# The sum of an expert's two result halves: by GpSimd from copies that ScalarE makes, in place of VectorE from the accumulation bank

## The chip, the cores and the metric

The kernel runs on one core of a Trainium2 chip. The core has five engines that each run their own queue of instructions in order and meet only at semaphores: TensorE (PE in the profile, with its weight loads as PEld), VectorE (DVE), ScalarE (ACT), GpSimd (POOL) and SyncE (SP, which here only issues DMAs). The metric is device time in microseconds. The kernel before took 1299.65 us (median of three runs, 1297.51 to 1302.85).

## The reference, cut to what matters

One layer of an encoder: conditioning, a combined projection, retention and forgetting attention, an output projection, a norm, and then a mixture of experts over 320 tokens (256 of a prompt, 64 of a sample). Each token goes to two of 32 experts. The part that the change touches is this:

```python
def expert_block(args):
    e, t, g = args
    a, u = jnp.split(h[t] @ w_e_in[e], 2, axis=-1)
    return ((jax.nn.silu(a) * u) @ w_e_out[e]) * g[:, None]
```

Here `h[t]` are the rows of the tokens of expert `e`, `w_e_in[e]` is 1024 x 1024 and `w_e_out[e]` is 512 x 1024, all in 32-bit floats. The rows that the experts give are added up per token, and a last norm follows.

## The kernel before, in words

The projections up to the router take the first 700 us or so. Then come the **items**: one per expert, each with up to 64 tokens (here 32 items). All products are made from split numbers: ScalarE copies a weight tile of 128 x 2048 from `w_raw` into `w_hi` (rounded, `item_hi`), and VectorE subtracts to get the rest, `w_lo` (`item_lo`). The tokens' rows are split in the same way, and their two parts stand side by side as the 128 columns of the stationary operand. So a product leaves 128 rows in the accumulation banks: rows 0 to 63 hold the sum for the high part of the tokens, rows 64 to 127 that for the low part. The two halves have to be added; this is the sum of the title.

For a result of the second product (`y`, 64 x 1024, in banks 2 and 3) this was done in two steps: ScalarE copies the low half out of the bank into `yLo` (`y_low`, L986), and VectorE adds the high half, read from the bank, to it and writes `ySb` (`y_sum`, L1590). GpSimd then scatters the 64 rows of `ySb` to a scratch in DRAM by an indirect DMA (`scatter_item`, L747) and, once per item, gathers the rows of the next tokens (`gather_item`, L741). In the last items the same is done in a loop with indices read at run time (`next_gather`, `store_item`).

Nothing plans the order: each engine's program is written out by hand as a loop over items, software-pipelined. In the turn of item e TensorE makes products 0 and 1 of item e, transposes the hidden rows of item e-1 (`hidden_T`, L1983), makes products 2 and 3 of item e, transposes the next tokens (L1957), and makes the second product of item e-1 (split product 4 and the plain one, L1976). ScalarE in the same turn: `item_hi` 0, `silu`, `item_hi` 1, `y_low` of item e-2, `item_hi` 2, `hidden_high`, `item_hi` 3 and 4, `au_low`, `x_high`. VectorE: `item_lo` 0, `hidden`, `item_lo` 1, `y_sum` of item e-2, `item_lo` 2, `hidden_low`, `item_lo` 3 and 4, `au_sum`, `x_low`. SyncE issues six weight DMAs of 1 MB per item, each as soon as its buffer is free.

The semaphores around the change: `y_lo` counts ScalarE's copies, `y_drained` the sums, `y_written` the landed scatters (16 each). Three engines wait for them: TensorE before it overwrites banks 2 and 3, GpSimd before it scatters, and whoever makes the sum before it overwrites `ySb`.

Of the kernel before, what the change touches and what calls it, by code (L numbers as in the profile page):

```python
# [8 lines left out]
F32 = mybir.dt.float32  # L9
# [4 lines left out]
ALU = mybir.AluOpType  # L14
ACT = mybir.ActivationFunctionType
# [6 lines left out]
P = 128  # L22
# [9 lines left out]
SLOTS = 64  # L32
# [71 lines left out]
def build_layer(nc, i, o, scratch):  # L104
# [26 lines left out]
    def at(name, shape, dt, offset):  # L131
        size = int(np.prod(shape[1:])) * (2 if dt == BF16 else 4)
        assert PH + offset + size <= END, (name, PH, offset, size)
        return nc.alloc_sbuf_tensor_at(name, shape, dt, offset=PH + offset)
# [86 lines left out]
    def rt(name, shape, dt=F32):  # L221
        t = at(name, shape, dt, ro["n"])
        ro["n"] += (int(np.prod(shape[1:])) * (2 if dt == BF16 else 4) + 31) // 32 * 32
        assert ro["n"] <= 32768
        return t
# [32 lines left out]
    item = rt("choice_item", [P, 3, 2])  # L258
# [26 lines left out]
    hdT = at("hiddenT", [P, 4, 2 * SLOTS], F32R, 45056)  # L285
    yLo = at("y_low", [SLOTS, 2, 512], F32, 47104)
    ySb = at("y_item", [SLOTS, 2, 512], F32, 51200)

    yg = at("y_choice", [P, 3, 2, D], F32, 57344)
    g2p = at("g2_prompt", [P, D], F32, 81920)  # L290
# [4 lines left out]
    banks = ctx.enter_context(nc.psum_tensor("banks", [P, 8, 512], F32))  # L295
    bank = [banks[:, b, :] for b in range(8)]

    def sem(name):
        return ctx.enter_context(nc.semaphore(name))

    raw_landed = [sem(f"raw_landed{s}") for s in range(NRAW)]
    hi_done, lo_done, used = sem("hi_done"), sem("lo_done"), sem("stream_used")
# [30 lines left out]
    h_tr, hh_hi, hh_split, y_lo, y_drained, y_written, fills_done = (  # L333
        sem(n) for n in ("hidden_transposed", "hidden_hi", "hidden_split", "y_low_copied", "y_drained", "y_written", "fills_done"))
# [127 lines left out]
    def sub(e, j):  # L462

        return E0 + 6 * (e - 1) + j
# [103 lines left out]
    def _(pool):  # L568
# [168 lines left out]
        def gather_item(e):  # L737

            if e:
                pool.wait_ge(x_trans, e)  # L740
            nc.gpsimd.indirect_dma_start(xg[:], None, h2d[:, :], bass.IndirectOffsetOnAxis(ap=idx[:, e:e + 1], axis=0),  # L741
                                         bounds_check=T - 1, oob_is_err=False).then_inc(x_landed, 16)

        def scatter_item(e):

            pool.wait_ge(y_drained, e + 1)
            nc.gpsimd.indirect_dma_start(yd[:, :], bass.IndirectOffsetOnAxis(ap=row[:, e:e + 1], axis=0),  # L747
                                         ySb[:].rearrange("p a b -> p (a b)"), None,
                                         bounds_check=2 * T - 1, oob_is_err=False).then_inc(y_written, 16)

        gather_item(0)

        def hold(place=0):

            nc.gpsimd.tensor_tensor(turn[:, place:place + 1], ident[0:1, 0:1], ident[0:1, 0:1], ALU.mult)
# [8 lines left out]
            nc.gpsimd.indirect_dma_start(xg[:], None, h2d[:, :], bass.IndirectOffsetOnAxis(ap=idx1[:, 0:1], axis=0),  # L764
                                         bounds_check=T - 1, oob_is_err=False).then_inc(x_landed, 16)

        def store_item(e):

            pool.wait_ge(y_written, 16 * e)
            nc.gpsimd.tensor_copy(row1[:], row[:, bass.ds(e, 1)]).then_inc(row_cp, 1)  # L770
            pool.wait_ge(row_cp, e + 3 - STATIC)
            pool.wait_ge(y_drained, e + 1)
            hold(1)
            nc.gpsimd.indirect_dma_start(yd[:, :], bass.IndirectOffsetOnAxis(ap=row1[:, 0:1], axis=0),
                                         ySb[:].rearrange("p a b -> p (a b)"), None,
                                         bounds_check=2 * T - 1, oob_is_err=False).then_inc(y_written, 16)
# [9 lines left out]
        n_items = NE + pool.value_load(nit[0:1, 0:1], min_val=0, max_val=EXTRA - 1)  # L786

        for t in range(3):
# [2 lines left out]
            st.settle()  # L791
            st(nc.gpsimd.tensor_tensor(x1[0:rows, t, :], x1[0:rows, t, :], l1b[0:rows, :], ALU.add), x1_ready)
        gather_item(3)
        scatter_item(0)
        for e in range(3, STATIC):
            gather_item(e + 1)
            scatter_item(e - 2)
        with pool.Fori(STATIC, n_items) as e:
            next_gather(e)
            store_item(e - 2)  # L800
        store_item(n_items - 2)
        store_item(n_items - 1)


    TS = [("ret", 0), ("fox", 1), ("mix", 2)]
# [2 lines left out]
    def _(act):  # L808
# [160 lines left out]
        def item_hi(e, j):  # L969
            act.wait_ge(raw_landed[j], 16 * (E0 // NRAW + e))  # L970
            act.wait_ge(used, E0 + j - NSPL + 1 if isinstance(e, int) and e == 1 else split_free(e, j))
            ss = SPLIT_SLOT[j]
            nc.scalar.activation(whi[ss][:], raw[j][:], ACT.Copy).then_inc(hi_done, 1)  # L973

        def x_high(e):

            act.wait_ge(x_trans, e + 1)
            nc.scalar.activation(xT[:, :, 0:SLOTS], bank[4][:, :].rearrange("p (k c) -> p k c", k=KD), ACT.Copy).then_inc(x_hi, 1)

        def silu(e):  # L980
            act.wait_ge(au_drained, e + 1)
            nc.scalar.activation(aA[:], auS[:, 0, :], ACT.Silu).then_inc(silu_ok, 1)

        def y_low(e, end_sub):
            act.wait_ge(used, end_sub + 1)
            nc.scalar.activation(yLo[:], banks[SLOTS:P, 2:4, :], ACT.Copy).then_inc(y_lo, 1)  # L986

        def hidden_high(e):
            act.wait_ge(h_tr, e + 1)
            nc.scalar.activation(hdT[:, :, 0:SLOTS], bank[5][:, 0:4 * SLOTS].rearrange("p (k c) -> p k c", k=4), ACT.Copy).then_inc(hh_hi, 1)  # L990

        def au_low(after):
            act.wait_ge(used, after + 1)
            nc.scalar.activation(auLo[:], banks[SLOTS:P, 0:2, :], ACT.Copy).then_inc(au_lo, 1)  # L994
# [4 lines left out]
        au_low(N0 + 3)  # L999
        x_high(1)  # L1000

        def item(e, second):
            item_hi(e, 0)
            silu(e - 1)
            item_hi(e, 1)
            if second:
                y_low(e - 2, sub(e - 1, 5))
            item_hi(e, 2)
            hidden_high(e - 1)
            item_hi(e, 3)  # L1010
            item_hi(e, 4)
            au_low(sub(e, 3))
            x_high(e + 1)

        item(1, False)
        act.wait_ge(nit_ready, 1)
        n_items = NE + act.value_load(nit[0:1, 0:1], min_val=0, max_val=EXTRA - 1)
        with act.Fori(2, n_items) as e:
            item(e, True)
        item_hi(n_items, 0)  # L1020
        silu(n_items - 1)
        item_hi(n_items, 1)
        y_low(n_items - 2, sub(n_items - 1, 5))
        hidden_high(n_items - 1)
        act.wait_ge(y_drained, n_items - 1)
        y_low(n_items - 1, sub(n_items, 1))
        def first_gate(t):
            rows = P if t < 2 else DEC
            act.wait_ge(yg_in[t], 16)
# [24 lines left out]
    def _(dve):  # L1054
# [522 lines left out]
        def hidden(e):  # L1577
            dve.wait_ge(silu_ok, e + 1)
            V.tensor_tensor(hid[:], aA[:], auS[:, 1, :], ALU.mult).then_inc(hid_ok, 1)
# [3 lines left out]
            V.tensor_tensor(hdT[:, :, SLOTS:], bank[5][:, 0:4 * SLOTS].rearrange("p (k c) -> p k c", k=4),  # L1583
                            hdT[:, :, 0:SLOTS].bitcast(F32), ALU.subtract).then_inc(hh_split, 1)

        def y_sum(e, written):
            if written:
                dve.wait_ge(y_written, e * 16)
            dve.wait_ge(y_lo, e + 1)
            V.tensor_tensor(ySb[:], banks[0:SLOTS, 2:4, :], yLo[:], ALU.add).then_inc(y_drained, 1)  # L1590

# [2 lines left out]
        au_sum(0)  # L1594
        x_low(1)

        def item_steps(e, second, third):
            item_lo(e, 0)
            hidden(e - 1)
            item_lo(e, 1)  # L1600
            if second:
                y_sum(e - 2, third)
            item_lo(e, 2)
            hidden_low(e - 1)
            item_lo(e, 3)
            item_lo(e, 4)
            au_sum(e)
            x_low(e + 1)

        item_steps(1, False, False)  # L1610
        item_steps(2, True, False)
        n_items = NE + dve.value_load(nit[0:1, 0:1], min_val=0, max_val=EXTRA - 1)
        with dve.Fori(3, n_items) as e:
            item_steps(e, True, True)
        item_lo(n_items, 0)
        hidden(n_items - 1)
        item_lo(n_items, 1)
        y_sum(n_items - 2, True)
        hidden_low(n_items - 1)
        y_sum(n_items - 1, True)  # L1620

        dve.wait_ge(tail_in, 64)
        dve.wait_ge(x1_ready, 3)
# [48 lines left out]
    def _(pe):  # L1672
# [320 lines left out]
        def item_products(e, second):  # L1993
            pe.wait_ge(x_split, e + 1)
            pe.wait_ge(au_drained, e)
            for j in range(2):
                product(split_sub(e, j), SPLIT_SLOT[j], 0, xT, 2 * j, j == 0, False)
            hidden_T(e - 1)
            for j in range(2, 4):
                product(split_sub(e, j), SPLIT_SLOT[j], 0, xT, 2 * j, False, j == 3)  # L2000
            x_transpose(e + 1)
            if second:
                pe.wait_ge(y_drained, e - 1)
            pe.wait_ge(hh_split, e)
            product(split_sub(e, 4), SPLIT_SLOT[4], 2, hdT, 0, True, False)
            product_plain(e, PLAIN, 2, hdT, 2)
# [3 lines left out]
        n_items = NE + pe.value_load(nit[0:1, 0:1], min_val=0, max_val=EXTRA - 1)  # L2010
        with pe.Fori(2, n_items) as e:
            item_products(e, True)
        hidden_T(n_items - 1)
        pe.wait_ge(y_drained, n_items - 1)
        pe.wait_ge(hh_split, n_items)
        product(split_sub(n_items, 0), SPLIT_SLOT[0], 2, hdT, 0, True, False)
        product(split_sub(n_items, 1), SPLIT_SLOT[1], 2, hdT, 2, False, True)
# [27 lines left out]
```

## Time and profile before

| | |
|---|---|
| median of three runs | 1299.65 us |
| the profiled execution's own time | 1297.03 us |
| its span in the trace | 1295.2 us |
| busy: PE, DVE, ACT, POOL | 85%, 69%, 49%, 21% |
| moved by DMA | 303.33 MB |

The span is what the trace covers, from the first to the last instruction; the 1.8 us between it and the execution's time lie outside. The busy shares are means over all stages, and the stages have different limits, so they do not say what a change in one stage is worth. For that one reads a single period of the stage: which engine waits for which instruction just before the period closes. The items run from about 710 us to 1257 us, and one turn of the loop lasts 16.4 us.

### The profile page before, as it was taken

To read this page: it belongs to the slowest core of one execution; us is meant where nothing else is said; L and a number is where in the kernel's file an instruction comes from. 1 tells how busy PE (TensorE), PEld (TensorE's weight loads), DVE (VectorE), ACT (ScalarE), POOL (GpSimd) and SP (SyncE) were. 2 spreads that over 40 slices of the span, in tenths; PEclk is the share of its full clock that TensorE was granted. 3 is DMA by queue.
4 is the path that set the end of the run, shared out by engine and by line. 5 is a ranking of instruction groups with operands and counts; after the bars stand their busy time and mean duration, and the time that the engine had idled before them with its cause. 6 is when DMAs were issued, how large, how long until landed. Compare 5 with 4: busy or idle time off the path is not lost.

```text
span 1295.2 us, 13399 instructions
## 1 busy us (share of the span) xinstructions
PE 1104.2 (85%) x4460; PEld 761.4 (59%) x4460; DVE 894.2 (69%) x974; ACT 634.2 (49%) x639; POOL 267.6 (21%) x227
## 2 busy tenths in 40 slices
PE   5798899888899999999854799999999999999960
PEld 2365568566687666678644556666666666666640
DVE  3868843367464333345596699999999999999957
ACT  3654232222322222332221477777777777777732
POOL 0331940010001000000460741111111111111210
PEclk8798989988999555589785699999999999999985
DMA  9767243153725500024623589999999999999933
GB/s 321 253 238 257 94 152 130 48 169 104 272 73 137 205 0 0 0 98 162 213 68 109 190 336 389 389 393 393 395 395 393 397 391 396 394 390 400 397 110 116
DMA packets 102661, 303.33 MB, mean 234 GB/s; under 512 B 10740, under 2 KB 10788, under 8 KB 102118
## 3 DMA queue, kind: packets, MB, share of 16 engines
q1 hardware_dynamic: 92888, 282.75, 58.6%
q0 software_dynamic: 9744, 20.19, 5.2%
q8 instruction: 18, 0.29, 0.1%
q14 instruction: 11, 0.09, 0.0%
HBM read 299.97 MB, written 14.73 MB: 243 GB/s over the span
## 4 chain that ended last, share of the span: by engine, by line
PE 59%; DVE 18%; DMA 7%; ACT 7%; issue 5%; POOL 4%; SPq 0%; ACTq 0%; POOLq 0%; DVEq 0%
PE banks L1968 9%; PE banks L1976 7%; PE banks L1964 7%; PE banks L1694 6%; PE banks L1700 6%; DVE w_lo L1566 6%; ACT w_hi L973 5%; PE banks L1696 4%; DMA w_raw<-in_w_in 3%; DVE w_lo L1061 3%; PE banks L1727 2%; PE banks L1957 2%; ACT w_hi L816 2%; PE banks L1983 1%; DMA w_raw<-in_w_ada 1%
## 5 line engine op out<-in xcount | busy, mean ns | idle before, releaser
L1566 DVE TENSOR_TENSOR w_lo<-w_raw,w_hi 128x2048 fp32r<-128x2048 f32 x157 | 361.3, 2318 | 36.8 <-ACT w_hi L973 36.8
L973 ACT ACTIVATE w_hi<-w_raw 128x2048 fp32r<-128x2048 f32 x157 | 295.5, 1903 | 0.2 <-issue 0.2
L1061 DVE TENSOR_TENSOR w_lo<-w_raw,w_hi 128x2048 fp32r<-128x2048 f32 x72 | 173.2, 2423 | 137.8 <-ACT w_hi L816 137.7
L816 ACT ACTIVATE w_hi<-w_raw 128x2048 fp32r<-128x2048 f32 x72 | 136.5, 1910 | 210.5 <-PE banks L1700 94.7
L1968 PE MATMUL banks<-w_lo,xT_item 128*128 128x512 f32 x512 | 150.5, 416 | 45.2 <-DVE w_lo L1566 45.2
L1964 PE MATMUL banks<-w_hi,xT_item 128*128 128x512 f32 x512 | 158.9, 433 | 4.2 <-ACT w_hi L973 2.8
L1694 PE MATMUL banks<-w_hi,h_hi 128*128 128x512 f32 x384 | 142.2, 411 | 13.1 <-ACT w_hi L816 12.6
L1968 PEld LDWEIGHTS banks<-w_lo,xT_item 128*128 128x128 f32 x512 | 93.5, 193 | 91.3 <-DVE w_lo L1566 73.1
L1964 PEld LDWEIGHTS banks<-w_hi,xT_item 128*128 128x128 f32 x512 | 96.0, 193 | 39.1 <-issue 14.3
L1976 PE MATMUL banks<-w_raw,hiddenT 128*128 128x512 f32 x248 | 111.4, 592 | 0.0
L1700 PE MATMUL banks<-w_lo,h_hi 128*128 128x512 f32 x384 | 108.2, 404 | 2.4 <-DVE w_lo L1061 2.4
L747 POOL DMA_INDIRECT scratch_y<-y_item,slot_row x29 | 62.8, 2166 | 229.2 <-DVE y_item L1590 212.5
L1696 PE MATMUL banks<-w_hi,h_lo 128*128 128x512 f32 x256 | 105.2, 411 | 0.0
L1694 PEld LDWEIGHTS banks<-w_hi,h_hi 128*128 128x128 f32 x384 | 75.1, 196 | 34.0 <-ACT w_hi L816 14.9
L1700 PEld LDWEIGHTS banks<-w_lo,h_hi 128*128 128x128 f32 x384 | 73.6, 193 | 22.3 <-DVE w_lo L1061 4.6
L1976 PEld LDWEIGHTS banks<-w_raw,hiddenT 128*128 128x128 f32 x248 | 47.0, 189 | 47.3 <-issue 44.5
L741 POOL DMA_INDIRECT x_item<-scratch_h,slot_token x32 | 32.3, 1009 | 183.1 <-PE banks L1957 153.9
L994 ACT ACTIVATE au_low<-banks 64x1024 f32<-64x1024 f32 x32 | 32.8, 1024 | 62.2 <-PE banks L1968 62.2
L1696 PEld LDWEIGHTS banks<-w_hi,h_lo 128*128 128x128 f32 x256 | 50.9, 199 | 11.9
L1717 PE MATMUL banks<-w_lo,c_parts 128*64 128x512 f32 x96 | 34.1, 488 | 15.6 <-DVE w_lo L1061 15.2
L986 ACT ACTIVATE y_low<-banks 64x1024 f32<-64x1024 f32 x32 | 32.8, 1024 | 26.4 <-PE banks L1976 17.3
L1575 DVE TENSOR_TENSOR au_sum<-banks,au_low 64x1024 f32<-64x1024 f32 x32 | 38.9, 1216 | 7.7 <-ACT au_low L994 5.2
(438 smaller groups left out, 1579.3 us busy)
## 6 DMA issues: line engine op xcount, KB each, us to landing
w_raw<-in_w_e_in SPq DMA_DIRECT2D x128, 1024.0 KB, 7.3
w_raw<-in_w_e_out SPq DMA_DIRECT2D x64, 1024.0 KB, 6.0
w_raw<-in_w_in SPq DMA_DIRECT2D x32, 1024.0 KB, 9.0
w_raw<-in_w_ada SPq DMA_DIRECT2D x24, 1024.0 KB, 7.2
bias_rows<-in_b_in SPq DMA_DIRECT2D x16, 256.0 KB, 4.8
w_raw<-in_w_ret_proj SPq DMA_DIRECT2D x4, 1024.0 KB, 17.2
w_raw<-in_w_fox_proj SPq DMA_DIRECT2D x4, 1024.0 KB, 18.8
w_raw<-in_w_o SPq DMA_DIRECT2D x4, 1024.0 KB, 5.1
```

The costliest lines, as they stand in the source:

```text
L747: nc.gpsimd.indirect_dma_start(yd[:, :], bass.IndirectOffsetOnAxis(ap=row[:, e:e + 1], axis=0), ySb[:].rearrange("p a b -> p (a b)"), None ...
L816: nc.scalar.activation(whi[n % NSPL][:], raw[n % NRAW][:], ACT.Copy).then_inc(hi_done, 1)
L973: nc.scalar.activation(whi[ss][:], raw[j][:], ACT.Copy).then_inc(hi_done, 1)
L1061: V.tensor_tensor(wlo[n % NSPL][:], raw[n % NRAW][:], whi[n % NSPL][:].bitcast(F32), ALU.subtract).then_inc(lo_done, 1)
L1566: V.tensor_tensor(wlo[ss][:], raw[j][:], whi[ss][:].bitcast(F32), ALU.subtract).then_inc(lo_done, 1)
L1575: V.tensor_tensor(auS[:], banks[0:SLOTS, 0:2, :], auLo[:], ALU.add).then_inc(au_drained, 1)
L1694: mm(b[:, :], H[:, k, cols], whi[n % NSPL][:, kk, :], start=(k == 0), stop=False)
L1696: mm(b[:, :], L[:, k, cols], whi[n % NSPL][:, kk, :], start=False, stop=False)
L1700: last = mm(b[:, :], H[:, 4 * s + kk, cols], wlo[n % NSPL][:, kk, :], start=False, stop=(s == 1 and kk == 3))
L1964: mm(bank[b0 + half], X[:, k0 + kk, :], whi[ss][:, 2 * kk + half, :], start=(first and kk == 0), stop=False)
L1968: last = mm(bank[b0 + half], X[:, k0 + kk, :], wlo[ss][:, 2 * kk + half, :], start=False, stop=(final and kk == 1))
L1976: last = mm(bank[b0 + half], X[:, k0 + kk, :].bitcast(F32), raw[rs][:, 2 * kk + half, :], start=False, stop=(kk == 1))
```

## The change

ScalarE now copies both halves out of the banks, the low one into `yLo` and the high one into a new tile `yHi`, one after the other (`y_halves`); only the second copy counts up `y_lo`. Before the pair it waits for the sum of the item before (`y_drained`), since that sum still reads the two tiles. GpSimd adds `yHi` and `yLo` into `ySb` (`sum_item`) and then scatters as before. VectorE's sum goes from its loop; it keeps the sum of the very last item, which is still made from the bank. TensorE waits for the copies (`y_lo`) instead of the sum before it overwrites banks 2 and 3. The first turn with a sum is written out ahead of ScalarE's loop; of VectorE's two written-out turns one goes.

```diff
+    yHi = at("y_high", [SLOTS, 2, 512], F32, 55296)
...
+        def sum_item(e):
+
+            pool.wait_ge(y_lo, e + 1)
+            nc.gpsimd.tensor_tensor(ySb[:], yHi[:], yLo[:], ALU.add).then_inc(y_drained, 1)
+
...
-        def store_item(e):
+        def store_item(e, summed=True):
...
+            if summed:
+                sum_item(e)
...
         gather_item(3)
+        sum_item(0)
         scatter_item(0)
         for e in range(3, STATIC):
             gather_item(e + 1)
+            pool.wait_ge(y_written, 16 * (e - 2))
+            sum_item(e - 2)
             scatter_item(e - 2)
...
-        def y_low(e, end_sub):
+        def y_halves(e, end_sub, first):
+
+            act.wait_ge(used, end_sub + 1)
+            if not first:
+                act.wait_ge(y_drained, e)
+            nc.scalar.activation(yLo[:], banks[SLOTS:P, 2:4, :], ACT.Copy)
+            nc.scalar.activation(yHi[:], banks[0:SLOTS, 2:4, :], ACT.Copy).then_inc(y_lo, 1)
...
             if second:
-                y_low(e - 2, sub(e - 1, 5))
+                y_halves(e - 2, sub(e - 1, 5), first)
...
-        y_low(n_items - 2, sub(n_items - 1, 5))
+        y_halves(n_items - 2, sub(n_items - 1, 5), False)
...
             item_lo(e, 1)
-            if second:
-                y_sum(e - 2, third)
             item_lo(e, 2)
...
         item_lo(n_items, 1)
-        y_sum(n_items - 2, True)
         hidden_low(n_items - 1)
-        y_sum(n_items - 1, True)
+        y_sum(n_items - 1)
...
             if second:
-                pe.wait_ge(y_drained, e - 1)
+                pe.wait_ge(y_lo, e - 1)
```

VectorE's queue in the loop over items, before. The `w_lo` rows are `item_lo` 0 to 3 (L1566), the `hidden` row makes the hidden rows, `y_item` is the sum:

```order
L1566 TENSOR_TENSOR w_lo_58<-w_raw_49,w_hi_55 128x2048 [waits hi_done]
L1579 TENSOR_TENSOR hidden<-a_silu,au_sum 64x512 [waits silu_done]
L1565 REGISTER_ALU
L1566 TENSOR_TENSOR w_lo_59<-w_raw_50,w_hi_56 128x2048 [waits hi_done]
L1588 ISA
L1590 TENSOR_TENSOR y_item<-banks,y_low 64x1024 [waits y_low_copied,y_written]
L1565 REGISTER_ALU
L1566 TENSOR_TENSOR w_lo_60<-w_raw_51,w_hi_57 128x2048 [waits hi_done]
L1583 TENSOR_TENSOR hiddenT<-banks,hiddenT 128x4x64 [waits hidden_hi]
L1565 REGISTER_ALU
L1566 TENSOR_TENSOR w_lo_58<-w_raw_52,w_hi_55 128x2048 [waits hi_done]
```

The same place of the changed kernel:

```order
L1587 TENSOR_TENSOR w_lo_58<-w_raw_49,w_hi_55 128x2048 [waits hi_done]
L1600 TENSOR_TENSOR hidden<-a_silu,au_sum 64x512 [waits silu_done]
L1586 REGISTER_ALU
L1587 TENSOR_TENSOR w_lo_59<-w_raw_50,w_hi_56 128x2048 [waits hi_done]
L1586 REGISTER_ALU
L1587 TENSOR_TENSOR w_lo_60<-w_raw_51,w_hi_57 128x2048 [waits hi_done]
L1604 TENSOR_TENSOR hiddenT<-banks,hiddenT 128x4x64 [waits hidden_hi]
L1586 REGISTER_ALU
L1587 TENSOR_TENSOR w_lo_58<-w_raw_52,w_hi_55 128x2048 [waits hi_done]
```

The sum is gone from between `item_lo` 1 and `item_lo` 2; the rest stands as it stood.

ScalarE's queue at the same place of the changed kernel, from `silu` to `hidden_high` (before, the `y_high` row was not there and the `y_low` row waited for `stream_used` alone):

```order
L993 ACTIVATE a_silu<-au_sum 64x512 [waits au_drained]
L982 REGISTER_ALU [waits raw_landed1]
L984 ACTIVATE w_hi_56<-w_raw_50 128x2048 [waits stream_used]
L997 REGISTER_ALU
L1000 ACTIVATE y_low<-banks 64x1024 [waits y_drained,stream_used]
L1001 ACTIVATE y_high<-banks 64x1024
L982 REGISTER_ALU [waits raw_landed2]
L984 ACTIVATE w_hi_57<-w_raw_51 128x2048 [waits stream_used]
L1010 ACTIVATE hiddenT<-banks 128x4x64 [waits hidden_transposed]
```

So `item_hi` 2 and `hidden_high` now stand behind two copies instead of one.

GpSimd's queue in two turns of the part written out, in the changed kernel (before, the `y_item` rows were not there):

```order
L742 DMA x_item<-scratch_h,slot_token 64x1024 [waits x_transposed]
L755 TENSOR_TENSOR y_item<-y_high,y_low 64x1024 [waits y_low_copied,y_written]
L748 DMA scratch_y<-y_item,slot_row 640x1024 [waits y_drained]
L742 DMA x_item<-scratch_h,slot_token 64x1024 [waits x_transposed]
L755 TENSOR_TENSOR y_item<-y_high,y_low 64x1024 [waits y_low_copied,y_written]
L748 DMA scratch_y<-y_item,slot_row 640x1024 [waits y_drained]
```

The sum has moved in between the gather and the scatter of each turn.

## Rows read from the trace of the kernel before

**Rows 1.** Windows: length, busy us and count per engine, PE clock, DMA share, GB/s

```profile
756.00:1232.00 476.00, 436.96 (x1803) 288.51 (x1803) 438.03 (x292) 364.12 (x291) 91.11 (x62) 1.00 1.02 394
```

**Rows 2.** Chain that ended last, one turn: start us, us, what

```profile
958.64 1.20 PE banks L1968 x4
...
970.73 1.91 ACT w_hi L973
...
972.67 2.30 DVE w_lo L1566
...
975.02 1.20 PE banks L1968 x4
```

**Rows 3.** Timeline of VectorE, same turn: start, us, line, operation [idle before]

```profile
966.17 2.27 DVE L1566 TENSOR_TENSOR w_lo<-w_raw,w_hi 128x2048 fp32r<-128x2048 f32 x1
968.37 1.21 DVE L1590 TENSOR_TENSOR y_item<-banks,y_low 64x1024 f32<-64x1024 f32 x1
969.51 2.27 DVE L1566 TENSOR_TENSOR w_lo<-w_raw,w_hi 128x2048 fp32r<-128x2048 f32 x1
971.71 0.41 DVE L1583 TENSOR_TENSOR hiddenT<-banks,hiddenT 128x256 fp32r<-128x256 f32 x1
972.67 4.49 DVE L1566 TENSOR_TENSOR w_lo<-w_raw,w_hi 128x2048 fp32r<-128x2048 f32 x2 [0.56 <-ACT w_hi L973]
```

**Rows 4.** Timeline of ScalarE, same turn

```profile
966.17 1.02 ACT L986 ACTIVATE y_low<-banks 64x1024 f32<-64x1024 f32 x1 [0.53 <-PE banks L1976]
967.10 1.90 ACT L973 ACTIVATE w_hi<-w_raw 128x2048 fp32r<-128x2048 f32 x1
970.45 0.39 ACT L990 ACTIVATE hiddenT<-banks 128x256 fp32r<-128x256 f32 x1 [1.44 <-PE banks L1983]
```

**Rows 5.** Groups of the page: busy, mean ns | idle before

```profile
L973 ACT ACTIVATE w_hi<-w_raw 128x2048 fp32r<-128x2048 f32 x157 | 295.5, 1903 | 0.2 <-issue 0.2
```

**Rows 6.** Timeline of GpSimd, first turns of the items, where it multiplies and adds

```profile
725.52 2.39 POOL L790 TENSOR_TENSOR x<-x,ln_w 128x1024 f32<-128x1024 f32 x1
...
746.41 4.33 POOL L792 TENSOR_TENSOR x<-x,ln_b 64x1024 f32<-64x1024 f32 x1
750.88 2.85 POOL L741 DMA_INDIRECT x_item<-scratch_h,slot_token  x1
```

**Rows 7.** Timeline of VectorE in the same stretch

```profile
726.46 3.60 DVE L1566 TENSOR_TENSOR w_lo<-w_raw,w_hi 128x2048 fp32r<-128x2048 f32 x1 [0.61 <-ACT w_hi L973]
...
740.37 8.11 DVE L1566 TENSOR_TENSOR w_lo<-w_raw,w_hi 128x2048 fp32r<-128x2048 f32 x2 [1.37 <-ACT w_hi L973]
...
750.13 2.75 DVE L1566 TENSOR_TENSOR w_lo<-w_raw,w_hi 128x2048 fp32r<-128x2048 f32 x1
752.81 0.68 DVE L1579 TENSOR_TENSOR hidden<-a_silu,au_sum 64x512 f32<-64x512 f32 x1
```

**Rows 8.** Groups of GpSimd by shape: busy, mean ns | idle before

```profile
L591 POOL TENSOR_TENSOR rot_tmp<-ret_qk,pack 64x512 f32<-64x512 f32 x1 | 1.3, 1298 | 0.0
```

**Rows 9.** Timeline of GpSimd and VectorE: the scatter, and a releaser in the last turns

```profile
970.38 2.20 POOL L747 DMA_INDIRECT scratch_y<-y_item,slot_row  x1 [8.03 <-DVE y_item L1590]
...
1230.45 1.21 DVE L1590 TENSOR_TENSOR y_item<-banks,y_low 64x1024 f32<-64x1024 f32 x1
...
1231.74 2.17 POOL L755 TENSOR_TENSOR turn<-pack 1x1 f32<-1x1 f32 x1 [6.97 <-DVE y_item L1590]
```

**Rows 10.** DMA issues: KB each, median us to landing

```profile
scratch_y<-y_item,slot_row POOLq DMA_INDIRECT x29, 7.4
```

**Rows 11.** Timeline of the end of the items, all engines

```profile
1244.63 2.28 DVE L1566 TENSOR_TENSOR w_lo<-w_raw,w_hi 128x2048 fp32r<-128x2048 f32 x1
...
1245.68 0.38 ACT L990 ACTIVATE hiddenT<-banks 128x256 fp32r<-128x256 f32 x1
1246.83 1.21 DVE L1590 TENSOR_TENSOR y_item<-banks,y_low 64x1024 f32<-64x1024 f32 x1
...
1248.61 2.07 PE L1964 MATMUL banks<-w_hi,hiddenT 128*128 128x512 f32 x4 [3.23 <-DVE hiddenT L1583]
```

More of the change, by code:

```diff
@@ L801, in _ @@
         store_item(n_items - 2)
-        store_item(n_items - 1)
+        store_item(n_items - 1, False)
     TS = [("ret", 0), ("fox", 1), ("mix", 2)]
@@ L982, in silu, with y_low @@
             nc.scalar.activation(aA[:], auS[:, 0, :], ACT.Silu).then_inc(silu_ok, 1)
-        def y_low(e, end_sub):
+        def y_halves(e, end_sub, first):
[4 more added lines that the diff above has]
+            nc.scalar.activation(yHi[:], banks[0:SLOTS, 2:4, :], ACT.Copy).then_inc(y_lo, 1)
+        def y_low(end_sub):
             act.wait_ge(used, end_sub + 1)
@@ L1000, in _, with item @@
         x_high(1)
-        def item(e, second):
+        def item(e, second, first=False):
             item_hi(e, 0)
@@ L1015, in _ @@
         item(1, False)
+        item(2, True, True)
         act.wait_ge(nit_ready, 1)
         n_items = NE + act.value_load(nit[0:1, 0:1], min_val=0, max_val=EXTRA - 1)
-        with act.Fori(2, n_items) as e:
+        with act.Fori(3, n_items) as e:
             item(e, True)
@@ L1022, in _ @@
         item_hi(n_items, 1)
-        y_low(n_items - 2, sub(n_items - 1, 5))
+        y_halves(n_items - 2, sub(n_items - 1, 5), False)
         hidden_high(n_items - 1)
         act.wait_ge(y_drained, n_items - 1)
-        y_low(n_items - 1, sub(n_items, 1))
+        y_low(sub(n_items, 1))
         def first_gate(t):
@@ L1584, in hidden_low, with y_sum @@
                             hdT[:, :, 0:SLOTS].bitcast(F32), ALU.subtract).then_inc(hh_split, 1)
-        def y_sum(e, written):
-            if written:
-                dve.wait_ge(y_written, e * 16)
+        def y_sum(e):
+            dve.wait_ge(y_written, e * 16)
             dve.wait_ge(y_lo, e + 1)
@@ L1595, in _, with item_steps @@
         x_low(1)
-        def item_steps(e, second, third):
+        def item_steps(e):
             item_lo(e, 0)
@@ L1608, in item_steps @@
             x_low(e + 1)
-        item_steps(1, False, False)
-        item_steps(2, True, False)
+        item_steps(1)
         n_items = NE + dve.value_load(nit[0:1, 0:1], min_val=0, max_val=EXTRA - 1)
-        with dve.Fori(3, n_items) as e:
-            item_steps(e, True, True)
+        with dve.Fori(2, n_items) as e:
+            item_steps(e)
         item_lo(n_items, 0)
@@ L2013, in _ @@
         hidden_T(n_items - 1)
-        pe.wait_ge(y_drained, n_items - 1)
+        pe.wait_ge(y_lo, n_items - 1)
         pe.wait_ge(hh_split, n_items)
```

## The prediction

> **What bounds the kernel now.** I read the windows first, to cut the items out of the whole, then the chain that ended last inside one turn, and then the timelines of the engines around the place that is changed. From 756 to 1232 us the loop over items runs undisturbed: PE is busy 437 and DVE 438 of 476 us, ACT 364, POOL 91, and the granted clock is 1.00, the 2.4 GHz level [rows 1]. Two engines at 92% do not tell which one sets the turn; the chain does. It goes through PE from product 3 of one item (958.64) to the transposition of the hidden rows, which releases ACT's `hidden_high` at 970.45 [rows 4]; behind that stands `item_hi` 3 at 970.73, then DVE (`item_lo` 3 at 972.67), and back to PE for the low half of product 3 (975.02) [rows 2]. From 958.64 to 975.02 is the turn: 16.38 us. DVE's sum is not in this chain. After it come `item_lo` 2 and `hidden_low`, and then DVE sits idle 0.56 us until ACT has made `item_hi` 3 [rows 3]. ACT waited 1.44 us for the transposition [rows 4]. The weights are not what is waited for: before its 157 `item_hi` ACT was idle 0.2 us in all [rows 5].
>
> So the turn has one number that matters here, the slack of DVE ahead of `item_lo` 3. Back-to-back instructions of DVE start 0.06 to 0.08 us before the row of the one ahead ends (966.17 + 2.27 = 968.44, next start 968.37 [rows 3]); take 0.07. `hidden_low` ends at 971.71 + 0.41 = 972.12, so `item_lo` 3 could have started at 972.05 and started at 972.67. The slack is 0.62 us. What delays `item_lo` 2 by less costs nothing, and every microsecond beyond it lengthens each turn.
>
> **What the change removes.** DVE's sum, 1.21 us [rows 3]. Alone this is worth nothing in the loop: it makes the idle time ahead of `item_lo` 3 longer, since ACT, released by PE, is late next.
>
> **What it adds on ACT.** One more copy of 64 x 1024 from the bank, which I take to cost what `y_low` does: 1.02 us, 0.93 until the next instruction starts (966.17 to 967.10) [rows 4]. `item_hi` 2 starts at 968.03 instead of 967.10 and ends at 969.93; the 1.44 us of idle time ahead of `hidden_high` shrink to 0.5, and `item_hi` 3 stays at 970.73. The new wait for `y_drained` asks for a sum made a turn ago. For DVE, `item_lo` 2 becomes ready at about 969.97 in place of 969.51: 0.46, still inside the slack.
>
> **What it adds on GpSimd, and what that does to DVE.** The high copy ends at 967.10 + 1.02 = 968.12. In the last turns GpSimd took up a two-operand instruction (`turn`) 0.08 us after its releaser: DVE's sum ended at 1230.45 + 1.21 = 1231.66, and the row of `turn` starts at 1231.74 [rows 9]. So it asks for the sum at 968.20. Now the trace shows what GpSimd additions and DVE subtractions do to each other when both read two operands from SBUF. POOL's multiplication at 725.52 took 2.39 us with nobody in its way. DVE's `w_lo` at 726.46 then took 3.60 instead of 2.28: it stood still until the multiplication was nearly over (726.46 + 3.60 - 2.28 = 727.78, and the multiplication's row ends at 727.91). The addition at 746.41 is on 64 partitions, as the new sum is, and shows the other direction: it took 4.33, waiting for a `w_lo` that ended at 740.37 + 8.11 = 748.48, and ended at 750.74, 2.26 later; the `w_lo` at 750.13 then took 2.75 and so went on at 750.60 [rows 6, 7]. Two numbers follow: a GpSimd sum of 1024 elements per partition ends 2.26 us after the DVE instruction that it waited for, and DVE goes on 0.14 before its row ends. (`turn`, a single element, took 2.17 beside the `w_lo` that followed the sum: the same wait.)
>
> Put into the turn: at 968.20 DVE is in `item_lo` 1, which ends at 968.44 [rows 3]. The sum waits for that, runs, and ends at 968.44 + 2.26 = 970.70. `item_lo` 2, ready at 969.97, goes on at 970.56, which is 1.05 later than the 969.51 of before. Of this 0.62 is slack; 0.43 us remain in every turn. `item_lo` 3 starts at 973.10, PE's product 3 and all that follows the same 0.43 later. Product 2's low half waits too (for `item_lo` 2 until 972.83), but ends by 974.1, ahead of product 3's at 975.4.
>
> The Trainium skill weighs this more heavily. "SBUF — State Buffer", section "Who interferes with whom", says that a VectorE instruction with two SBUF inputs and a GpSimd instruction that reads SBUF exclude each other, and that the second to issue blocks for the whole instruction of the first. By that the sum would hold VectorE for its full row, until 968.44 + 2.39 = 970.83, and each turn would cost 0.70 us, the 30 turns 21, and the time would be 1320. The rows above agree on the exclusion, but show 0.27 us less of it per sum; I go by the rows.
>
> **Scatter and gather.** The scatter moves behind the sum. At 970.38 it took 2.20 us and ended 0.80 after the `w_lo` beside it (971.78) [rows 9, 3]; behind the sum it will wait for `item_lo` 2 in the same way, until 972.83 + 0.80 = 973.6. It does not block DVE: while the gather at 750.88 ran to 753.73, `hidden` began at 752.81 and took its usual 0.68 [rows 6, 7]. It lands 7.4 - 2.2 = 5.2 us after that [rows 10], at about 979, and the next sum needs `ySb` at 985. The gather is asked for at about 978, when POOL has long been free. TensorE's wait for the copies in place of the sum is met earlier than before; it was not waited for.
>
> **The end.** In the last turn PE waits 3.23 us for `hidden_low`, and DVE's sum, from 1246.83, stands straight ahead of that [rows 11]. Without it `hidden_low` waits for ACT, whose `hidden_high` comes 0.93 later than 1245.68, and for `item_lo` 1, which ends at 1244.63 + 2.28 = 1246.91; it starts at about 1246.95, where it started as the sum ended (1248.0), and PE gains 1.0 us. The GpSimd sum there ends at 1249.2 and its scatter is written before the last sum needs it.
>
> **The sum.** The sums of the turns of item 2 to 31 are 30; 30 x 0.43 = 12.9, less 1.0 at the end: 11.9 us. On the profiled execution's 1297.03 that is 1308.9; this execution lies 2.6 below the median of the runs shown, and on the median it is 1311.5. I predict 1311.
>
> The bounds of what no row shows, the place of the sum in the turn: below, it hits DVE for no more than the slack, and 0 remains; above, it starts as late as the scatter did, 0.80 us after its releaser (969.58 to 970.38 [rows 3, 9]) instead of 0.08. Then it runs from 968.92 to 971.31 unhindered, `item_lo` 2 starts at 971.17, 1.66 late, and a turn costs 1.04: 31 us. I take the low delay, because the row at 1231.74 is the same kind of instruction, and the scatter's is not.
>
> **Rivals.**
>
> *Hidden in the slack, not slower.* If the sum on 64 partitions took about 1.3 us, as a GpSimd row of 64 x 512 did (1.30 [rows 8]), it would end near 969.8, before ACT is ready at 969.97, the delay would be 0.46, and the turn would not move: 1.0 us off at the end, 1298.7. It decides at a sum that ends by 970.27 (969.51 + 0.62 + 0.14), 1.83 us after `item_lo` 1. Against it: the row on 64 partitions with 1024 elements took its 2.26 [rows 6].
>
> *VectorE is the bound.* It is busy 92% of the stage; if that set the turn, taking 1.21 us from it would shorten each turn by up to that, 36 us in 30, at most to 1263. The Trainium skill, "Perfetto Trace Analysis", section "Optimizing Scalar/DVE Operations", has it that moving work from a saturated VectorE to ScalarE or GpSimd may make sense, and adds that the port shared with GpSimd may take the gain away. Against this rival stand the 0.56 us of idle time in each turn and the chain without the sum [rows 2, 3].
>
> *The sum comes late or hits twice.* Started 0.8 late, as above, 1330; the same if the sum and the scatter together also held up `item_lo` 3.
>
> **How the numbers follow.** Forecast, a turn longer by 0.25 to 0.75 us (1306 to 1321): 0.70. Late sum, 1321 to 1331: 0.11. Hidden in the slack, 1297 to 1302: 0.16. VectorE the bound: 0.03. 0.5% is 6.5 us, about what a measurement of this kernel can tell from no change; the first two cases lie beyond it, so slower 0.81, same 0.16, faster 0.03. The range from 1301 to 1325 takes the forecast, the nearer half of the late case and the edge of the hidden one.
>
> **What would show it.** Right: one more GpSimd row per turn, `y_item`, of about 2.5 us that starts near the end of `item_lo` 1; the `w_lo` behind it at about 2.85 us instead of 2.27, the other four unchanged; no idle time of DVE ahead of `item_lo` 3; the scatter starting later; turns of 16.8 us. Wrong: a `w_lo` of 2.27 beside the sum (no exclusion), a sum that starts after `item_lo` 1 has ended, ACT late ahead of `hidden_high`, or PE's clock below 1.00 in the loop because its gaps grow.

## The result and the profile after

The changed kernel took 1315.38 us (median of five runs, 1308.94 to 1316.66) against 1299.70 us: a ratio of 1.0103, 95% interval 1.0078 to 1.0128. It is slower by 15.7 us; the forecast was 11.3 on the median, 1311.

The windows of the changed kernel (columns as in [rows 1]) show the loop over items, then one turn in the middle of it:

```profile
756.00:1240.00 484.00, 433.40 (x1769) 288.25 (x1770) 413.50 (x259) 386.11 (x314) 156.69 (x89) 0.99 1.00 380
985.00:1002.00 17.00, 15.56 (x62) 10.87 (x61) 13.75 (x10) 12.83 (x12) 5.22 (x3) 0.90 1.00 381
```

DVE is busy 85% where it was 92%, so it did give work away, and the loop is longer all the same. The timeline of VectorE over one turn answers to [rows 3] (start, us, line, operation, idle before):

```profile
968.83 2.28 DVE L1587 TENSOR_TENSOR w_lo<-w_raw,w_hi 128x2048 fp32r<-128x2048 f32 x1
972.73 2.86 DVE L1587 TENSOR_TENSOR w_lo<-w_raw,w_hi 128x2048 fp32r<-128x2048 f32 x1 [1.62 <-ACT w_hi L984]
975.51 0.41 DVE L1604 TENSOR_TENSOR hiddenT<-banks,hiddenT 128x256 fp32r<-128x256 f32 x1
975.84 4.48 DVE L1587 TENSOR_TENSOR w_lo<-w_raw,w_hi 128x2048 fp32r<-128x2048 f32 x2
```

That of ScalarE to [rows 4]:

```profile
968.84 1.02 ACT L1000 ACTIVATE y_low<-banks 64x1024 f32<-64x1024 f32 x1 [0.54 <-PE banks L1992]
969.88 1.02 ACT L1001 ACTIVATE y_high<-banks 64x1024 f32<-64x1024 f32 x1
970.80 1.90 ACT L984 ACTIVATE w_hi<-w_raw 128x2048 fp32r<-128x2048 f32 x1
973.11 0.39 ACT L1010 ACTIVATE hiddenT<-banks 128x256 fp32r<-128x256 f32 x1 [0.42 <-PE banks L1999]
```

And GpSimd's, with the sum that is new and the scatter of [rows 9] behind it:

```profile
971.05 2.39 POOL L755 TENSOR_TENSOR y_item<-y_high,y_low 64x1024 f32<-64x1024 f32 x1 [6.03 <-ACT y_high L1001]
974.23 2.16 POOL L748 DMA_INDIRECT scratch_y<-y_item,slot_row  x1 [0.80 <-POOL y_item L755]
```

Read them together. `item_lo` 2 is ready at 972.73, as its row starts, but takes 2.86 us instead of the 2.28 of `item_lo` 1: it stands still for 0.58 us, beside a GpSimd sum that runs until 973.44. Then `hidden_low` and `item_lo` 3 follow without idle time, where 0.56 us stood before. ACT still has 0.42 us to spare ahead of `hidden_high`. No wait on a semaphore names the cause; only the longer row does. The chain that ended last in this turn shows it the same way (start us, us, what):

```profile
969.88 1.02 ACT y_high L1001
970.89 1.81 ACT w_hi L984
...
972.73 0.86 DVE w_lo L1587
973.59 1.76 issue
...
975.51 0.41 DVE hiddenT L1604
975.92 2.21 DVE w_lo L1587
978.13 0.04 issue
978.17 1.19 PE banks L1984 x4
```

It no longer runs through the transposition and `item_hi` 3 as in [rows 2] but through the second copy, `item_hi` 2 and the held-up `item_lo` 2.

Turns, taken from one `au_low` of ScalarE to the next, last 16.86 us instead of 16.38. Four in the second half last 17.7. In those TensorE runs behind its 1.44 us wait at the lower clock; in the second stretch above, which holds most of one such turn, the granted clock is 0.90. Its timeline there:

```profile
989.86 1.20 PE L1980 MATMUL banks<-w_hi,xT_item 128*128 128x512 f32 x4
992.50 2.08 PE L1984 MATMUL banks<-w_lo,xT_item 128*128 128x512 f32 x4 [1.44 <-DVE w_lo L1587]
994.38 1.80 PE L1980 MATMUL banks<-w_hi,xT_item 128*128 128x512 f32 x4
996.01 1.09 PE L1984 MATMUL banks<-w_lo,xT_item 128*128 128x512 f32 x4
```

Four matmuls took 2.08 and 1.80 us there (the 1.2 GHz level), where they take 1.2 and 1.1 in the other turns. The profiled executions add up so: from the first to the last `au_low` 515.35 us before and 534.91 after, +19.6; from there to the end 56.9 and 54.6, -2.3; up to the first `au_low`, before anything that was changed, 723.0 and 717.6, -5.4. The profiled difference of 11.9 us is thus close to the forecast by chance: from the first `au_low` on the difference is 17.3, and that of the medians, 15.7, is near it.

### The profile page after: what moved, and what is told of

The parts are those of the page before. It is cut to its first block, busy times and chain, and to the rows that moved or that the text cites. A ratio compares the mean times of both kernels' runs of the same rounds, so it can differ in the third digit from the quotient of the medians.

```text
span 1307.1 us, 13431 instructions
## 1 busy us (share of the span) xinstructions
PE 1105.5 (85%) x4460; PEld 764.2 (58%) x4460; DVE 876.2 (67%) x943; ACT 665.6 (51%) x670; POOL 337.5 (26%) x258
## 4 chain that ended last, share of the span: by engine, by line
PE 52%; DVE 20%; ACT 9%; issue 9%; DMA 6%; POOL 4%; SPq 0%; DVEq 0%; POOLq 0%; ACTq 0%
PE banks L1992 8%; DVE w_lo L1587 8%; PE banks L1710 6%; PE banks L1716 6%; PE banks L1984 6%; ACT w_hi L984 4%; PE banks L1712 4%; PE banks L1980 3%; DMA w_raw<-in_w_in 3%; ACT y_high L1001 2%; DVE w_lo L1082 2%; PE banks L1973 2%; PE banks L1743 2%; ACT w_hi L827 1%; DMA w_raw<-in_w_ada 1%
## 5 line engine op out<-in xcount | busy, mean ns | idle before, releaser
L1587 DVE TENSOR_TENSOR w_lo<-w_raw,w_hi 128x2048 fp32r<-128x2048 f32 x157 | 378.4, 2425 | 70.3 <-ACT w_hi L984 70.3
L1082 DVE TENSOR_TENSOR w_lo<-w_raw,w_hi 128x2048 fp32r<-128x2048 f32 x72 | 173.5, 2428 | 136.3 <-ACT w_hi L827 136.2
L1984 PE MATMUL banks<-w_lo,xT_item 128*128 128x512 f32 x512 | 153.2, 423 | 58.4 <-DVE w_lo L1587 58.4
L755 POOL TENSOR_TENSOR y_item<-y_high,y_low 64x1024 f32<-64x1024 f32 x31 | 74.1, 2389 | 185.0 <-ACT y_high L1001 185.0
L748 POOL DMA_INDIRECT scratch_y<-y_item,slot_row x29 | 61.4, 2116 | 24.3 <-POOL y_item L755 22.1
L1730 PE MATMUL banks<-w_hi,c_parts 128*64 128x512 f32 x96 | 32.6, 471 | 12.9 <-ACT w_hi L827 12.9
```

Source lines behind the costliest of these rows:

```text
L755: nc.gpsimd.tensor_tensor(ySb[:], yHi[:], yLo[:], ALU.add).then_inc(y_drained, 1)
L1082: V.tensor_tensor(wlo[n % NSPL][:], raw[n % NRAW][:], whi[n % NSPL][:].bitcast(F32), ALU.subtract).then_inc(lo_done, 1)
L1587: V.tensor_tensor(wlo[ss][:], raw[j][:], whi[ss][:].bitcast(F32), ALU.subtract).then_inc(lo_done, 1)
L1984: last = mm(bank[b0 + half], X[:, k0 + kk, :], wlo[ss][:, 2 * kk + half, :], start=False, stop=(final and kk == 1))
```

## The experiments

My theory: GpSimd's sum and VectorE's `w_lo`, each with two operands in SBUF, exclude each other, and the sum stands where VectorE has no slack left for it. Rivals: ScalarE's second copy; the longer way over GpSimd (scatter, buffers); any work of GpSimd at that time. The table gives the usual turn of the profiled execution, the longest `item_lo` between 790 and 1200 us, and the ratio to the kernel before:

```
                         turn us   w_lo max   ratio, 95% interval
before                   16.38     2.29       1
changed                  16.86     2.86       1.0103 [1.0078, 1.0128]
copies alone             16.37     2.29       0.9977 [0.9957, 0.9996]
memsets for the sum      16.37     2.29       0.9968 [0.9948, 0.9988]
sum twice                18.75+    4.16       a single run: 1419.6 us
half of the sum          16.37     2.29       0.9956 [0.9938, 0.9974]
7/8 of the sum           16.59     2.59       1.0036 [1.0019, 1.0052]
matmuls in the gap       16.86     2.86       1.0069 [1.0045, 1.0093]
sum moved                16.37     2.33       0.9999 [0.9981, 1.0017]
item_hi 3 ahead          16.2-16.3 2.30       0.9999 [0.9982, 1.0016]
```

**The copies alone.** To the kernel before:

```diff
-            nc.scalar.activation(yLo[:], banks[SLOTS:P, 2:4, :], ACT.Copy).then_inc(y_lo, 1)
+            nc.scalar.activation(yLo[:], banks[SLOTS:P, 2:4, :], ACT.Copy)
+            nc.scalar.activation(yHi[:], banks[0:SLOTS, 2:4, :], ACT.Copy).then_inc(y_lo, 1)
```

> The kernel before with one part of the change alone: ScalarE makes both copies and counts y_lo after the second; VectorE still makes the sum from the bank and the low copy (the high copy is not read). My theory (GpSimd's read of SBUF holds up item_lo 2): the second copy ends about 968.2, before item_lo 1 ends, so the sum starts when it did; item_lo 2 becomes ready 0.57 us later than before, inside the 0.62 us of slack: turn 16.38 us, time that of before within 0.3%. Rival (the cost of the change is ScalarE's second copy): the turn grows by 0.5 us or more, to 16.9 or 17.4.

The turn is 16.37. ScalarE's copy costs nothing; that rival falls. It does use up nearly all of the slack, since VectorE has no idle time left ahead of `item_lo` 3 (the last row, which holds `item_lo` 3 and 4):

```profile
965.64 0.42 DVE L1585 TENSOR_TENSOR hiddenT<-banks,hiddenT 128x256 fp32r<-128x256 f32 x1
966.03 4.50 DVE L1568 TENSOR_TENSOR w_lo<-w_raw,w_hi 128x2048 fp32r<-128x2048 f32 x2
```

**Writes instead of the sum.** To the changed kernel:

```diff
-            nc.gpsimd.tensor_tensor(ySb[:], yHi[:], yLo[:], ALU.add).then_inc(y_drained, 1)
+            if not isinstance(e, int):
+                hold(1)
+            nc.gpsimd.memset(yTw[:], 1.0)
+            nc.gpsimd.memset(yTx[:], 2.0)
+            nc.gpsimd.memset(ySb[:], 3.0).then_inc(y_drained, 1)
```

> The changed kernel with GpSimd's sum replaced by three memsets of 64 x 1024 (about 2.9 us, they write SBUF and read nothing; the sums of items are left out, all but the last). My theory (VectorE is held up by GpSimd's reads): no w_lo is longer than 2.29 us, turn 16.38 us, no slow turns, and so VectorE's sum, gone here, was worth nothing in the loop; time 1 to 2 us below before. Rival (any GpSimd work of that length, its writes too, excludes VectorE): w_lo 2 grows to about 3.4 us, turn about 17.4. Rival (VectorE's load is the bound): turn about 15.2.

Timeline of GpSimd and, below, the `item_lo` 2 beside it:

```profile
969.03 0.95 POOL L759 MEMSET y_spare<- 64x1024 f32 x1 [6.00 <-ACT y_high L1007]
969.92 0.95 POOL L760 MEMSET y_spare<- 64x1024 f32 x1
970.81 0.95 POOL L761 MEMSET y_item<- 64x1024 f32 x1
```

```profile
970.74 2.29 DVE L1593 TENSOR_TENSOR w_lo<-w_raw,w_hi 128x2048 fp32r<-128x2048 f32 x1 [1.62 <-ACT w_hi L990]
```

GpSimd is at work from 969.03 to 971.76, past the start of `item_lo` 2, which takes its plain 2.29 us. So it is not GpSimd's being busy, nor its writes. The turn is 16.37 without VectorE's sum, as it is with it: the 1.21 us taken from VectorE were worth nothing, and VectorE's load is not the bound.

**The sum twice.**

```diff
-            nc.gpsimd.tensor_tensor(ySb[:], yHi[:], yLo[:], ALU.add).then_inc(y_drained, 1)
+            nc.gpsimd.tensor_tensor(yTw[:], yHi[:], yLo[:], ALU.add)
+            nc.gpsimd.tensor_tensor(ySb[:], yHi[:], yLo[:], ALU.add).then_inc(y_drained, 1)
```

> The changed kernel with GpSimd's sum made twice in each turn (once into a spare tile). My theory: the second sum is held up by item_lo 2, ends 2.26 us after it, and holds up item_lo 3 as the first did item_lo 2; item_lo 3 goes on 1.87 us later than in the changed kernel, turn 18.7 us at the full clock, up to 19.6 where the clock falls in the longer gap of TensorE. Rival (the sum costs only by its place in GpSimd's queue, through the scatter and the buffers): turn within 0.2 us of 16.86.

GpSimd, then VectorE, in one turn:

```profile
960.89 2.39 POOL L757 TENSOR_TENSOR y_spare<-y_high,y_low 64x1024 f32<-64x1024 f32 x1 [7.42 <-ACT y_high L1004]
963.25 4.44 POOL L758 TENSOR_TENSOR y_item<-y_high,y_low 64x1024 f32<-64x1024 f32 x1
```

```profile
962.57 2.87 DVE L1590 TENSOR_TENSOR w_lo<-w_raw,w_hi 128x2048 fp32r<-128x2048 f32 x1 [3.09 <-ACT w_hi L987]
965.36 0.41 DVE L1607 TENSOR_TENSOR hiddenT<-banks,hiddenT 128x256 fp32r<-128x256 f32 x1
965.69 6.35 DVE L1590 TENSOR_TENSOR w_lo<-w_raw,w_hi 128x2048 fp32r<-128x2048 f32 x2
```

They take turns. The second sum stands still until `item_lo` 2 ends at 965.44 and ends 2.25 us later; `item_lo` 3 and 4 take 6.35 us instead of 4.48, so `item_lo` 3 went on 1.87 late, which is the number expected. Turns with TensorE at the full clock are 18.75 us. Most are longer, up to 22.7: TensorE's gap ahead of the low half of product 3 has grown to 2.27 us, and the clock is 0.89 over the loop. I had allowed for 19.6.

**A shorter sum.** Half of the columns, and 896 of 1024 (the rest of each row stays zero):

```diff
-            nc.gpsimd.tensor_tensor(ySb[:], yHi[:], yLo[:], ALU.add).then_inc(y_drained, 1)
+            nc.gpsimd.tensor_tensor(ySb[:, :, 0:256], yHi[:, :, 0:256], yLo[:, :, 0:256], ALU.add).then_inc(y_drained, 1)
```

> The changed kernel with GpSimd's sum cut to half of its columns (64 x 512; the other half of each row is left at zero). By GpSimd's rows of 64 x 512 the sum takes 1.30 us, so it ends 1.24 us after item_lo 1, before ScalarE has made item_hi 2. My theory: nothing is held up, w_lo 2 is 2.29 us, turn 16.37, no turns at the lower clock, time 1 to 2 us below before. Rival (any read of GpSimd beside VectorE's work costs, in proportion to its length): turn 16.6.

> The same with 896 of 1024 columns (64 x 896, 2.12 us between the rows of 512 and 1024). My theory: it ends 0.27 us sooner than the full sum, w_lo 2 is about 2.58 us instead of 2.86, turn 16.86 - 0.27 = 16.59. Rival (in proportion to its length): turn 16.8.

GpSimd's sum and the `item_lo` 2 beside it, first with half of the columns, then with 896:

```profile
969.22 1.29 POOL L755 TENSOR_TENSOR y_item<-y_high,y_low 64x512 f32<-64x512 f32 x1 [6.03 <-ACT y_high L1003]
970.90 2.29 DVE L1589 TENSOR_TENSOR w_lo<-w_raw,w_hi 128x2048 fp32r<-128x2048 f32 x1 [1.62 <-ACT w_hi L986]
```

```profile
971.15 2.11 POOL L755 TENSOR_TENSOR y_item<-y_high,y_low 64x896 f32<-64x896 f32 x1 [6.03 <-ACT y_high L1003]
972.84 2.58 DVE L1589 TENSOR_TENSOR w_lo<-w_raw,w_hi 128x2048 fp32r<-128x2048 f32 x1 [1.62 <-ACT w_hi L986]
```

The turns are 16.37 and 16.59. The cost does not go with the length: half of the sum costs nothing, and the last 0.28 us of the whole sum are 0.27 us of the turn. Carried back at that rate, the cost is nothing for a sum that ends about 1.84 us after `item_lo` 1; the rival "hidden in the slack" had its turning point at 1.83. No sum that ends just there was run. The medians with half of the sum and with the memsets lie 5.8 and 4.1 us below before, where 1 to 2 were expected; the usual turns do not show where the rest comes from.

**The gap filled.** Five matmuls more in TensorE's 1.44 us wait:

```diff
+            for q in range(extra):
+                mm(bank[6 + q % 2], X[:, k0, :], whi[ss][:, q % 4, :], start=True, stop=True)
             pe.wait_ge(lo_done, n + 1)
...
-                product(split_sub(e, j), SPLIT_SLOT[j], 0, xT, 2 * j, False, j == 3)
+                product(split_sub(e, j), SPLIT_SLOT[j], 0, xT, 2 * j, False, j == 3, 5 if j == 2 else 0)
```

> The changed kernel with five matmuls more per turn, into a bank that nothing reads, between the two halves of product 2, where TensorE waits 1.44 us for item_lo 2. In the changed kernel four of 31 turns are 0.85 us longer (17.7) and show matmuls at the 1.2 GHz level behind that gap. Theory: the gap lets the clock fall; filled, all turns are 16.86 and none is at the lower level: 3.4 us less. Rival (the slow turns have another cause, such as a DMA): they stay, at every fourth turn from the middle of the loop on.

From the third turn on no turn is longer than 16.89 (17.08 for the first of them), and the gap is 0.27 us:

```profile
962.18 1.33 PE L1982 MATMUL banks<-w_hi,xT_item 128*128 128x512 f32 x5
963.78 1.20 PE L1986 MATMUL banks<-w_lo,xT_item 128*128 128x512 f32 x4 [0.27 <-DVE w_lo L1587]
```

So the 17.7 us turns come of the gap in TensorE's work, as far as one profiled execution of each kernel shows it; the long turns with the doubled sum fit this. From the second `au_low` to the last, 512.5 us became 509.3: 3.2 us less.

**The sum moved.** GpSimd waits for `au_low` and makes the sum beside `au_sum` and `x_low`; the gather follows it:

```diff
             pool.wait_ge(y_lo, e + 1)
+            if late:
+                pool.wait_ge(au_lo, e + 3)
...
         for e in range(3, STATIC):
-            gather_item(e + 1)
             pool.wait_ge(y_written, 16 * (e - 2))
             sum_item(e - 2)
+            if e + 2 <= STATIC:
+                gather_item(e + 2)
             scatter_item(e - 2)
```

> The changed kernel with one thing moved: GpSimd starts the sum of a turn when ScalarE has made au_low (a wait more), and gathers the next tokens after it. In that stretch VectorE makes au_sum and x_low, each with one operand in the banks, and then waits for item_hi 0: 2.5 us without an instruction that reads two operands from SBUF, and the sum is 2.39. My theory (the cost is the place of the sum): no w_lo is longer than 2.35 us, turn 16.37 to 16.45, no turns at the lower clock, time 1 to 3 us below before. Rival (the cost is the longer way over GpSimd, wherever it stands): turn 16.8 or more.

```profile
961.90 2.40 POOL L757 TENSOR_TENSOR y_item<-y_high,y_low 64x1024 f32<-64x1024 f32 x1 [8.16 <-ACT au_low L1018]
964.45 2.86 POOL L742 DMA_INDIRECT x_item<-scratch_h,slot_token  x1
967.61 2.47 POOL L748 DMA_INDIRECT scratch_y<-y_item,slot_row  x1 [0.30 <-issue]
```

VectorE beside it:

```profile
961.76 1.22 DVE L1600 TENSOR_TENSOR au_sum<-banks,au_low 64x1024 f32<-64x1024 f32 x1
962.90 0.67 DVE L1595 TENSOR_TENSOR xT_item<-banks,xT_item 128x512 fp32r<-128x512 f32 x1
964.19 2.29 DVE L1591 TENSOR_TENSOR w_lo<-w_raw,w_hi 128x2048 fp32r<-128x2048 f32 x1 [0.61 <-ACT w_hi L988]
```

The sum of the full 2.40 us ends at 964.30, as `item_lo` 0 begins (964.19), and holds nothing up: turn 16.37. `au_sum` and `x_low`, which read one operand from the banks, took their usual 1.22 and 0.67 us beside it, so it is VectorE's reads of two operands from SBUF that GpSimd's sum excludes. The way over GpSimd is free in the turn if it stands in the right place. The total is that of before and not the 1 to 3 us below that I expected: the second turn takes 19.5 us, 1.6 more than before, and in the last third turns of 16.5 to 17.2 us come up, in some of which ScalarE waits up to 0.9 us for weights.

**The bound itself.** To the kernel before, on ScalarE and in the same way (`item_lo` 3, `hidden_low`) on VectorE:

```diff
             item_hi(e, 2)
-            hidden_high(e - 1)
             item_hi(e, 3)
+            hidden_high(e - 1)
             item_hi(e, 4)
```

> The kernel before (sum on VectorE) with item_hi 3 ahead of hidden_high on ScalarE and item_lo 3 ahead of hidden_low on VectorE. My theory of what bounds the turn (PE's transposition of the hidden rows, then item_hi 3, item_lo 3, product 3): item_hi 3 no longer waits for the transposition, item_lo 3 follows item_lo 2 directly, product 3 ends 1.0 us sooner: turn 15.4, time about 29 us below before. Rival (the weight DMAs, with packets in flight all the time at 394 GB/s, set the turn): 16.3 to 16.4, and ScalarE waits for raw_landed.

Four turns last 15.39 to 15.56 us, as the chain had it, and then most settle at 16.2 to 16.3. The waits of the loop name why (who, for whom: us in total, times, longest):

```profile
ACT w_hi L973 <- DMA w_raw<-in_w_e_in: 29.5, 48, 1.0
```

Before, ScalarE had no such wait. Once the weights that had been loaded ahead are used up, the DMAs set the turn, at 399 GB/s from 780 to 1220 us, against 394 in the same stretch before. My rival had named this, and both were right in part: the chain through the transposition bounded the turn at 16.38, but the DMAs stood 0.15 us behind it. Whether their rate limits them or the wait for a free buffer is not shown.

What the short turns gave was lost at the start of the items: the second and third turn took 21.8 and 22.1 us (17.9 and 16.4 before), and the first three together 5.1 us more than before. In the second, GpSimd still has the norm's additions of [rows 6] to make, and a row that took 4.33 us before took three times as long, until 2.22 us after a `w_lo` of VectorE; the gather behind it came late, and in the third TensorE stood still for the tokens:

```profile
748.10 12.96 POOL L792 TENSOR_TENSOR x<-x,ln_b 64x1024 f32<-64x1024 f32 x1
756.57 2.27 DVE L1566 TENSOR_TENSOR w_lo<-w_raw,w_hi 128x2048 fp32r<-128x2048 f32 x1
761.22 0.98 POOL L741 DMA_INDIRECT x_item<-scratch_h,slot_token  x1 [0.17 <-issue]
764.97 1.43 PE L1957 MATMUL banks<-pack,x_item 64*128 64x64 f32 x9 [5.45 <-DMA x_item<-scratch_h,slot_token]
```

Its end 2.22 us after a `w_lo` fits the exclusion, here at GpSimd's cost. But VectorE also made instructions in between that read the banks, and why GpSimd did not come in at those is not shown.

**Two versions built on this, both slower.** One joined the moved sum and the new order, with the two copies after `item_hi` 4:

> The moved sum on GpSimd, the order of the run before it, and ScalarE's two copies of y after item_hi 4. If VectorE's 1.21 us matter once the slack is gone, the turn falls below that of the run with the new order alone, to PE's 15.0 us (its busy time in a turn); rival (DMA or ScalarE bind first): the same as with the new order alone or above.

It took 1349.16 us, a ratio of 1.0402 [1.0374, 1.0429]. The shortest turns are 14.70 us, below the 15.39 of the new order alone, but most are 16 to 25: the sum waits for the scatter ahead of it (93 us in all), the gather stands behind the sum, and TensorE waits for the tokens (49 us). The other made the sum in two halves, one in each place:

> A whole kernel from what the runs showed: GpSimd makes the sum in two halves of 512 columns, the first where the changed kernel has it (1.3 us end before item_hi 2 is made), the second when ScalarE has made au_low (1.3 us beside au_sum and x_low), and gathers the next tokens after that. My theory: neither half holds VectorE up, turn 16.37 to 16.4, the gather of the next tokens less late than with the whole sum there; time 2 to 5 us below before. Rival (the later scatter and gather meet the weight DMAs, which leave 0.15 us of room in a turn): late turns of 16.5 us and more, time that of before.

It took 1304.21, a ratio of 1.0034 [1.0018, 1.0050]: the first half now waits for the landing of a scatter that has become late, and so meets `item_lo` 2 again, in some turns.

```profile
966.58 2.76 POOL L748 DMA_INDIRECT scratch_y<-y_item,slot_row  x1 [0.30 <-issue]
971.94 1.28 POOL L755 TENSOR_TENSOR y_item<-y_high,y_low 64x512 f32<-64x512 f32 x1 [2.60 <-DMA scratch_y<-y_item,slot_row]
972.95 2.42 DVE L1592 TENSOR_TENSOR w_lo<-w_raw,w_hi 128x2048 fp32r<-128x2048 f32 x1 [1.62 <-ACT w_hi L989]
```

I did not see that wait coming. A whole kernel that is clearly faster than before did not come out of these runs.

## Why the prediction was right

*The bound and the slack* were right: with the copies alone VectorE's idle time is gone and the turn unchanged, and without VectorE's sum the turn is unchanged as well.

*ScalarE's copy* was put at 0.93 us until the next instruction; two copies from the banks in a row start 1.04 apart (968.84 and 969.88). So the sum's row starts only 0.06 us before `item_lo` 1 ended at 971.11, and not 0.24 before. It is the plain 2.39 long, so the wait for `item_lo` 1 that the prediction put here does not show in it; it ends 2.33 after `item_lo` 1, and the prediction had 2.26, so it mattered little.

*The exclusion* is shown: by the plain `w_lo` beside memsets, by the sums of three lengths, by the moved sum, and, in both directions, by the doubled one. `item_lo` 2 took 2.86 where about 2.85 was forecast, and the turn grew by 0.48, not 0.43. The Trainium skill's rule in "SBUF — State Buffer", "Who interferes with whom", holds here in its distinction too, that GpSimd instructions which only write do not exclude VectorE's. The block for a whole instruction, which the page words for VectorE's two-port modes, was put at 0.70 per turn in the prediction. VectorE goes on 0.13 before the sum's row ends (972.73 + 2.86 - 2.28 = 973.31, against 973.44).

*The end* gained 2.3 us and not 1.0. TensorE's wait for `hidden_low` fell from 3.23 [rows 11] to 2.27, as forecast, and behind the shorter wait its last products came back to the full clock sooner: the third group of four matmuls took 1.32 us, against 1.91 before.

*What was mis-sized* is the clock, which I had only among the signs of an error, and that sign came in: 0.99 over the loop. Four turns cost 0.85 each, 3.4 us. Filling the gap took these away. The second turn is 2.0 longer than before, but of this the sum cannot be the cause for the most part: the matmuls at the lower level run before the first sum starts, and with them 1.6 of the 2.0 us are already lost (TensorE begins the next item 8.85 us after `au_low`, in the kernel before 7.22 after it):

```profile
743.15 1.94 PE L1984 MATMUL banks<-w_lo,hiddenT 128*128 128x512 f32 x4 [1.27 <-DVE w_lo L1587]
744.89 4.52 PE L1992 MATMUL banks<-w_raw,hiddenT 128*128 128x512 f32 x8
751.59 2.39 POOL L755 TENSOR_TENSOR y_item<-y_high,y_low 64x1024 f32<-64x1024 f32 x1 [3.24 <-ACT y_high L1001]
```

The kernel before took 1.20 and 3.60 us for these matmuls. The long second turn stayed with the gap filled (19.96 us) and came up with half of the sum and with the moved sum (19.5 in both), but not with the memsets (17.9) or the sum in two halves (18.0). Why the clock was lower at this place in some executions stays open.

The sum by measured terms: 29 turns x 0.48 = 13.9, the four long turns 3.4, the second and third turn together 2.2, the end -2.3, makes 17.2, against 17.3 in the two profiled executions. Of these, 1.6 fall ahead of the first sum, and one pair of executions does not show whether they belong to the change.

## What to carry to other kernels

Before work is moved to GpSimd, look at which instructions of VectorE with two operands in SBUF it will stand beside, and read the cost from where the sum ends against the slack there, not from the load taken off. An engine that is busy 92% may still have nothing to gain. A loop that hangs on a chain may have the DMAs right behind it: test how far the next bound is before work goes into the first.

## What the runs showed that was not expected

Five matmuls of filling work per turn, useless in themselves, took 3.2 us out of the loop of the profiled execution. Whether they make the whole kernel quicker is less sure: the medians are 1309.6 us against 1315.4, from different sets of runs, but the intervals of the two ratios overlap. And with the order that frees the chain, the weight DMAs reached 399 GB/s over the loop and no more, where the loop before already drew 394: it was 1% from its next limit.
